# All late products in plain fp32: no split panels, `up` panels stationary, 16 slots for late panels

## The chip, the cores and the metric

One Trainium2 chip, a program on its 8 cores. The time is the device time in microseconds of the slowest core. Each core computes 64 of the 512 latent tokens of the output and repeats for itself the work that all tokens need (keys, values, the state chunks).

## The reference, cut to what matters

```python
SEQ, CTX_LEN, D_MODEL, SSM_WIDTH, FFN_HIDDEN = 512, 256, 1024, 512, 2816

def ssm_glu(y, w_glu):
    val, gate = jnp.split(jax.nn.gelu(y) @ w_glu, 2, axis=-1)
    return val * jax.nn.sigmoid(gate)

def merge_branches(a, s, gate_logits, w_out):
    ga, gs = jnp.split(gate_logits, N_BRANCH, axis=-1)
    return (jax.nn.sigmoid(ga) * a + jax.nn.sigmoid(gs) * s) @ w_out

def conv_ffn(h, p):
    u = dwconv3(h @ p["w_up"], p["conv_w"], p["conv_b"])
    val, gate = jnp.split(u, 2, axis=-1)
    return (jax.nn.silu(gate) * val) @ p["w_down"]

    # in hybrid_layer
    a_l = latent_attention(q_l, k_l, v_l, k_c, v_c) @ p["w_o_attn"]
    xs_f, xs_b = s5_states(u, p, xs_cf[:, -1], xs_cb[:, 0])
    s_l = ssm_glu(s5_readout(u, xs_f, xs_b, p), p["w_glu"])
    x = x + g1 * merge_branches(a_l, s_l, gl, p["w_out"])
    x = x + g2 * conv_ffn(modulate(rmsnorm(x, p["norm2_g"]), sh2, sc2), p)
```

All of it is float32. Ahead of this part stand the modulation vectors (`w_mod`), the input projection and the attention.

## The kernel before, in words

The program is written by hand, engine by engine, with semaphores; nothing reorders it. All weights come as 84 panels of at most 128x2048 floats (1 MB), in the order of `STREAM`, through one queue on SyncE (`load`, L557). `positions()` gives each panel a slot of SBUF; a slot is loaded again when the panel in it has been used (`used`, L472), and `GIVEN_BACK` is the order in which slots are expected to be free. The last 41 panels are the late ones: `glu` (4), `wout` (4), `up` (22), `down` (11). For them three ring slots (one of them taken out) and seven more (`LATE`, L69) are there, places that the state computation gives back one after another; `LATE` names the semaphore for each.

A core holds its 64 rows and one neighbour on either side (the convolution needs them), 66 in all. A product is made in `own_product` (L1721): the activations are stationary (128 x 66, transposed), the panel streams past in 256 or 512 columns, over 4 or 8 tiles of the contraction. For the late panels it takes three fp32r matmuls for each tile: upper part by upper part, lower by upper, upper by lower (`three`). So each late panel is split: `own_upper` (L532) writes its upper part (a copy to fp32r, on ScalarE, four of them on VectorE) into one of eight places `OWN_HI`, `own_lower` (L546) writes the rest over the panel itself (a subtraction, on GpSimd or VectorE). The strings `HI_BY` and `LO_BY` say who does it for which panel; in the `up` loop that is done `LEAD` = 7 panels ahead. The activations are split as well: `yT`, `mT`, `h2T`, `actT`.

The states come in four blocks of 8 groups. For each block VectorE turns, adds and scans `W`, makes the masks `SBD` and the local kernel `Kf`; SyncE stores `Kf` to DRAM and reads it back as `TTm` (8 transfers), and TensorE makes the block's output (`outputs(b)`). VectorE transposes it (`turn_outputs`), ScalarE applies GELU (`own_gelu`).

Then follow `glu` with sigmoid and gates, `merged` (turned by TensorE into `mT`), `wout`, the residual `x1`, and the second norm. The order of the norm is special here: `x1` is turned before it is scaled; the shift of the modulation is a 67th column of `h2T`; and `row_scale`, the inverse root, is only applied when the product of an `up` panel is read (`up_rows`, L1113). `turn_up` (L2044) turns this result `Usb` back with two small matmuls by `perm`, ScalarE and VectorE apply the three taps of the convolution (`conv_centre`, `conv_taps`), SiLU and product, VectorE splits the result into the two halves of `actT`. `down_product` (L2063) takes both halves as 128 stationary columns: rows 64 to 127 of its bank are added to rows 0 to 63 at the end (`fold`).

## Time and profile before

| | |
|---|---|
| time, median of 3 runs | 556.63 us (555.43 to 556.94) |
| profiled execution: span of the slowest core (7) | 555.4 us |
| spans of the eight cores | 547.2 to 555.4 us |
| TensorE matmuls / weight loads | 370.0 / 291.4 us, 2673 each |
| VectorE, GpSimd, ScalarE busy | 474.9, 378.0, 219.6 us |
| moved by the DMA engines | 97.89 MB, mean 176 GB/s |
| mean granted TensorE clock, die 0 / die 1 | 0.822 / 0.854 |

The span runs from the first to the last instruction of a core; the page gives no other time of the profiled execution. Its span lies 1.2 us below the median of the runs and within 0.1 us of the lowest. In the rows, PE is TensorE, PEld its weight loads, DVE VectorE, POOL GpSimd, ACT ScalarE, SPq the queue of SyncE. Behind the names of a matmul stand the stationary operand (128*66: partitions by columns) and the moving one (128x256). A product in plain fp32 shows as two matmul records, one in fp32r as one: eight contraction tiles of `gate` are x16. A merged row runs from the start of its first to the end of its last instruction; the ends of matmuls are modelled, so the pace is the distance between starts. Many small operations go through a helper and carry its line (L1164, L1699).

### The profile page before, as it was taken

What the parts mean: (1) busy time and instruction counts of PE and PEld (TensorE: products, weight loads), DVE (VectorE), ACT (ScalarE), POOL (GpSimd) and SP (SyncE); (2) the same over time, 40 slices, a digit from 0 to 9 for tenths busy, and PEclk for the clock granted to TensorE, in tenths of its full rate; (3) what the DMA queues carried; (4) which work ended last, traced back from release to release, by engine and by line L of the source; (5) the groups of instructions that cost most, each with busy time, mean ns of one, the idle gap of its engine ahead of it and who ended that gap; (6) DMA issues with size and microseconds to landing.
All of it is one profiled execution on the core that took longest, in us unless ns stands there. A gap on an engine that the chain in (4) does not pass through costs nothing.

```text
span 555.4 us, 7392 instructions; the slowest of 8 cores (547.2 to 555.4 us)
## 1 busy us (share of the span) xinstructions
PE 370.0 (67%) x2673; PEld 291.4 (52%) x2673; DVE 474.9 (86%) x754; ACT 219.6 (40%) x387; POOL 378.0 (68%) x370
## 2 busy tenths in 40 slices
PE   2178387996599508788604972828567867677984
PEld 0043386884476206457503850616567867666842
DVE  6484999989899996684999999795889889899996
ACT  2663225310342002447401733533347354545670
POOL 0496999999999998998996047385753727263431
PEclk9779698999699858999955998868778969697989
DMA  7997850798618704630101465764327629094630
GB/s 223 278 348 248 253 207 1 257 335 249 228 9 294 299 4 157 196 141 11 40 0 26 139 187 170 258 273 159 149 83 293 238 99 334 29 333 171 188 126 19
DMA packets 22229, 97.89 MB, mean 176 GB/s; under 512 B 3600, under 2 KB 8560, under 8 KB 12082
## 3 DMA queue, kind: packets, MB, share of 16 engines
q1 hardware_dynamic: 21250, 95.73, 51.4%
q10 hardware_dynamic: 944, 1.70, 0.8%
q8 instruction: 21, 0.34, 0.3%
q14 instruction: 14, 0.11, 0.1%
HBM read 95.09 MB, written 2.33 MB: 175 GB/s over the span
## 4 chain that ended last, share of the span: by engine, by line
DVE 37%; PE 13%; issue 6%; ACT 3%; DMA 1%; ACTq 0%; DVEq 0%
DVE ring_lo L550 5%; PE ps L1699 5%; DVE cv L1172 3%; DVE W L1548 3%; DVE actT L1164 3%; DVE actT L1662 3%; DVE s_sb L1164 3%; DVE W L1164 3%; DVE cv L1164 3%; DVE h2T_lo L1164 2%; DVE tmpA L1164 1%; ACT own_hi L542 1%; DMA ring<-in_panels 1%; PE ps L1925 1%; DVE tmpB L1164 1%
## 5 line engine op out<-in xcount | busy, mean ns | idle before, releaser
L550 POOL TENSOR_TENSOR ring_lo<-ring,own_hi 128x2048 fp32r<-128x2048 f32 x23 | 113.4, 4953 | 92.5 <-ACT own_hi L542 54.3
L542 ACT ACTIVATE own_hi<-ring 128x2048 fp32r<-128x2048 f32 x37 | 70.1, 1904 | 6.6 <-DMA ring<-in_panels 6.6
L1699 PE MATMUL ps<-own_hi,h2T_hi 128*67 128x256 f32 x176 | 54.3, 308 | 1.4 <-DVE h2T_lo L1164 1.4
L550 DVE TENSOR_TENSOR ring_lo<-ring,own_hi 128x2048 fp32r<-128x2048 f32 x18 | 53.2, 2964 | 0.1
L1699 PE MATMUL ps<-ring_lo,h2T_hi 128*67 128x256 f32 x176 | 53.2, 302 | 0.0
L1699 PE MATMUL ps<-own_hi,h2T_lo 128*67 128x256 f32 x176 | 52.8, 300 | 0.0
L1269 DVE SCALAR_TENSOR_TENSOR ring<-ring,c_row 128x1024 f32<-128x1024 f32 x32 | 43.0, 1358 | 3.5 <-DMA ring<-in_panels 2.9
L702 POOL TENSOR_TENSOR E<-E,zp 128x256 f32<-128x256 f32 (+5 forms) x56 | 40.0, 714 | 4.4
L1699 PE MATMUL ps<-ring,hoT 128*66 128x256 f32 (+1 forms) x160 | 35.9, 382 | 5.9 <-DMA ring<-in_panels 5.9
L1699 PE MATMUL ps<-ring,cs 128*2 128x256 f32 x80 | 22.5, 446 | 24.5 <-DMA ring<-in_panels 24.4
L1925 PE MATMUL ps<-CP,SBD 128*10 128x128 f32 x256 | 11.9, 346 | 38.3 <-DVE SBD L1164 38.3
L1129 ACT ACTIVATE cv<-ps,VEC 128x64 f32<-128x64 f32 x44 | 15.2, 398 | 45.9 <-DVE actT L1164 45.9
L2053 PE MATMUL ps<-perm,Usb 67*128 67x66 f32 x88 | 14.7, 296 | 28.1 <-DVE cv L1172 28.1
L1699 PEld LDWEIGHTS ps<-ring,hoT 128*66 128x66 f32 x160 | 22.7, 144 | 18.5 <-issue 8.3
L702 POOL TENSOR_TENSOR pt<-E,zp 128x256 f32<-128x256 f32 (+5 forms) x56 | 32.3, 576 | 0.0
L1172 DVE SCALAR_TENSOR_TENSOR cv<-ps,VEC,cv 128x64 f32<-128x64 f32 x88 | 22.8, 281 | 8.9 <-ACT cv L1129 7.3
L1925 PEld LDWEIGHTS ps<-CP,SBD 128*10 128x10 f32 x256 | 8.1, 114 | 41.1 <-DVE SBD L1164 39.6
L2053 PEld LDWEIGHTS ps<-perm,Usb 67*128 67x128 f32 x88 | 13.4, 217 | 29.4 <-ACT Usb L1120 22.4
L1699 PEld LDWEIGHTS ps<-own_hi,h2T_hi 128*67 128x67 f32 x176 | 27.3, 155 | 1.8 <-DVE h2T_lo L1164 1.8
L1699 PEld LDWEIGHTS ps<-ring,cs 128*2 128x2 f32 x80 | 7.4, 95 | 38.7 <-issue 16.9
L1699 PEld LDWEIGHTS ps<-ring_lo,h2T_hi 128*67 128x67 f32 x176 | 27.2, 154 | 0.0
L1699 PEld LDWEIGHTS ps<-own_hi,h2T_lo 128*67 128x67 f32 x176 | 27.0, 153 | 0.0
(311 smaller groups left out, 1240.7 us busy)
## 6 DMA issues: line engine op xcount, KB each, us to landing
ring<-in_panels SPq DMA_DIRECT2D x79, 1024.0 KB, 7.2
xall<-in_x SPq DMA_DIRECT2D x1, 2048.0 KB, 15.1
...
```

The costliest lines, as they stand in the source:

```text
L542: eng.activation(own_hi[OWN_HI_PLACE[s]][:, :], ring[SLOT[n]][:, :], ACT.Copy).then_inc(hi_made["A"], 1)
L550: eng.tensor_tensor(ring_lo[SLOT[n]][:, :], ring[SLOT[n]][:, :], own_hi[OWN_HI_PLACE[s]][:, :].bitcast(F32), ALU.subtract).then_inc(lo_mad ...
L702: ch(pool.tensor_tensor(o_, x_.to_broadcast(shape), y_.to_broadcast(shape), ALU.mult))
L1129: act.activation(cv[f % 2][:, v, :], bank[2 + f % 2][:, ROWS * v + 1:ROWS * v + 1 + OWN], ACT.Identity, scale=VEC[:, V_W1 + col:V_W1 + col ...
L1164: return V_.tensor_tensor(o_, x_, y_, op)
L1172: return V_.scalar_tensor_tensor(out=o_, in0=x_, scalar=s, in1=y_, op0=op0, op1=op1)
L1269: ins = V_.scalar_tensor_tensor(out=w[:, i, :] if last else vjunk[:, :], in0=w[:, i, :], scalar=1.0, in1=c_[:, :], op0=ALU.mult, op1=ALU.m ...
L1548: ch(V_.tensor_tensor_scan(w, r8[:, 16 * d + m:16 * d + m + 1].to_broadcast([P, NK]), w, 0.0, ALU.mult, ALU.add))
L1662: ch.step(V_.tensor_copy(actT[:, f, 0:OWN], cv[f % 2][:, 0, :]))
L1699: ins = pe.matmul(out_, w_, x_, start=(first and i == 0), stop=(last and i == len(wx) - 1))
L1925: pe.matmul(bank[Y_BANK[b]][32 * m:32 * m + WIN, P * g2:P * g2 + P], SBD[r][:, d, m, g2, :], CP_[b][:, r, d, m, GC * (1 - d):GC * (1 - d) ...
L2053: ins = pe.matmul(bank[2 + f % 2][:, ROWS * v:ROWS * v + ROWS], Usb[f % 3][:, P * v:P * v + P], perm[:, :], start=True, stop=True)
```

## The change

It takes all late products in plain fp32: `own_upper`, `own_lower`, `OWN_HI`, the activations' splits and the second column half of `actT` are gone. `glu` and `wout` keep their form (66 stationary columns) with one fp32 product for three. For `up` the roles are exchanged: a tile of the panel (128x128) is stationary, `h2T` (66 columns) moves, and the result comes out with the features on the partitions, so that `turn_up` and `Usb` go; the taps read the product's own bank. For that `h2T` must be complete before the product: `x1` is scaled by `row_scale` (`x1n`), turned with `perm`, multiplied by the gain, and `shiftT`, made by GpSimd from the shift and a mask of the columns, is added. `down` has 64 stationary columns and writes its two output halves to partitions 0 to 63 and 64 to 127 of one bank; there is no fold. Late panels have 16 slots, taken in turn: 14 places of the state computation and ring slots 0 and 2. Loads: one panel behind block 1, three behind block 2, one within block 3, the rest after it.

The core of the diff:

```diff
-LATE = ((197.375, "v_mm", 2), (181.25, "state_ready", 8), (138, "v_mm", 4), (24, "y_mm", 3), (32, "y_mm", 3),
-        (8, "state_ready", 16), (105, "yown_ready", 2))
+LATE = ((197.375, "v_mm", 2), (181.25, "state_ready", 8), (122, "u_group", 3 * NB), (130, "u_group", 3 * NB), (97, "v_mm", 3),
+        (113, "y_mm", 2), (138, "v_mm", 4), (24, "y_mm", 3), (32, "y_mm", 3), (8, "state_ready", 16),
+        (40, "y_mm", 4), (189.375, "y_mm", 4), (105, "yown_ready", 2), (173.25, "gelu_done", 6))
 SMALL = RING
 LATE_SLOTS = range(SMALL + 1, SMALL + 1 + len(LATE))
 N_SLOTS = SMALL + 1 + len(LATE)
 
+LATE_TURN = list(LATE_SLOTS)[:9] + [0, 2] + list(LATE_SLOTS)[9:]
...
-        s = min(slots, key=release)
+        s = LATE_TURN[(n - N_LATE) % len(LATE_TURN)] if n >= N_LATE else min(slots, key=release)
...
-HI_BY = "AAAA" + "AAAA" + ("AAAAD" * KF)[:KF] + "A" * (KF // 2)
-LO_BY = "PPPD" + "PPPD" + "PPPPD" + ("PDPDP" * KF)[:KF - 5] + ("DDP" * KF)[:KF // 2]
-LEAD = 7
...
                 if b == NB - 1:
-                    load(N_LATE + 2)
+                    load(N_LATE + 4)
                 sp.wait_ge(kf_out, 16 * b + 16)
                 if b:
                     sp.wait_ge(v_mm, b)
                 for j in range(L):
                     sp.dma_start(TTm[b % 2][GC * j:GC * j + GC, :, :],
                                  kf_dram[b].rearrange("(g c) m -> c g m", c=GC)[:, :, GC * j:GC * j + P]).then_inc(tt_in, 16)
-                if b in (1, 2):
-                    load(N_LATE + b - 1)
-            for n in range(N_LATE + 3, len(STREAM)):
+                if b == 1:
+                    load(N_LATE)
+                if b == 2:
+                    for i in range(1, 4):
+                        load(N_LATE + i)
+            for n in range(N_LATE + 5, len(STREAM)):
...
+            pool.wait_ge(mask_in, 16)
+            sh = [P, KD, ROWS]
+            pool.tensor_tensor(shiftT[:, :, :], modb[:, 24:32, 0, None].to_broadcast(sh), col_mask[:, None, :].to_broadcast(sh),
+                               ALU.mult).then_inc(shiftT_ready, 1)
+            pool.wait_ge(grow_mm, 1)
+            gate_diag(1)
...
+            ch.step(tt(row_scale[:, :], own_st[:, 14:15], row_mask[:, :], ALU.mult))
+            for j in range(2):
+                half = slice(512 * j, 512 * j + 512)
+                ts(x1n[:, half], x1[:, half], row_scale[:, 0:1]).then_inc(x1n_ready, 1)
+            V_.wait_ge(shiftT_ready, 1)
+            for j in range(2):
+                k = slice(4 * j, 4 * j + 4)
+                V_.wait_ge(x1_T, j + 1)
+                ch.step(tt(h2T[:, k, :], bank[j][:, 0:4 * ROWS].rearrange("p (k t) -> p k t", k=4),
+                           gain2[:, k, None].to_broadcast([P, 4, ROWS]), ALU.mult))
+                tt(h2T[:, k, :], h2T[:, k, :], shiftT[:, k, :], ALU.add).then_inc(h2_ready, 1)
...
-                ch.step(tt(cv[f % 2][:, 0, :], cv[f % 2][:, 0, :], sl[f % 2][:, :], ALU.mult))
-                ch.step(V_.tensor_copy(actT[:, f, 0:OWN], cv[f % 2][:, 0, :]))
-                tt(actT[:, f, OWN:], cv[f % 2][:, 0, :], actT[:, f, 0:OWN].bitcast(F32), ALU.subtract).then_inc(act_ready, 1)
-
-            def split_ahead(s):
-
-                if HI_BY[s] == "D":
-                    own_upper(V_, s)
-                if LO_BY[s] == "D":
-                    own_lower(V_, s)
+                tt(actT[:, f, :], cv[f % 2][:, 0, :], sl[f % 2][:, :], ALU.mult).then_inc(act_ready, 1)
...
-                if stage in OWN_SPLIT:
-                    hi, lo = own_parts(n, k_tiles)
-                    x_hi, x_lo = xT
-                    wx = [q_ for k in ks for q_ in three(x_hi[:, k, :], x_lo[:, k, :], hi[:, k, :], lo[:, k, :])]
-                    n_cols = PW // k_tiles
-                else:
-                    loaded(pe, n)
-                    w = ring[SLOT[n]][:, 0:width(n)].rearrange("p (k n) -> p k n", k=k_tiles)
-                    wx = [(xT[:, k, :], w[:, k, :]) for k in ks]
-                    n_cols = width(n) // k_tiles
-                ins = product(own_bank(stage, p)[0:rows, 0:n_cols], wx, first=opens, last=closes)
+                loaded(pe, n)
+                w = ring[SLOT[n]][:, 0:width(n)].rearrange("p (k n) -> p k n", k=k_tiles)
+                wx = [(xT[:, k, :], w[:, k, :]) for k in ks]
+                n_cols = width(n) // k_tiles
+                ins = product(own_bank(stage, p)[0:ROWS, 0:n_cols], wx, first=opens, last=closes)
...
+            for j in range(2):
+                pe.wait_ge(x1n_ready, j + 1)
+                for k in range(4):
+                    ins = pe.matmul(bank[j][:, ROWS * k:ROWS * k + ROWS], x1n[:, P * (4 * j + k):P * (4 * j + k) + P], perm[0:ROWS, :],
+                                    start=True, stop=True)
+                ins.then_inc(x1_T, 1)
+
+
+            def up_product(f):
+                n = N_OF["up"][f]
+                loaded(pe, n)
                 if f >= 2:
                     pe.wait_ge(cv_D, 2 * (f - 2) + 2)
+                w = ring[SLOT[n]][:, :].rearrange("p (k v n) -> p k v n", k=KD, v=2)
                 for v in range(2):
-                    ins = pe.matmul(bank[2 + f % 2][:, ROWS * v:ROWS * v + ROWS], Usb[f % 3][:, P * v:P * v + P], perm[:, :], start=True, stop=True)
-                ins.then_inc(up_T, 1)
-
-            for p in range(4):
-                pe.wait_ge(h2_lo, p + 1)
-                own_product("up", 0, (h2T_hi, h2T_lo), KD, range(2 * p, 2 * p + 2), ROWS + 1)
-            for f in range(1, KF):
-                own_product("up", f, (h2T_hi, h2T_lo), KD, rows=ROWS + 1)
-                turn_up(f - 1)
+                    for k in range(KD):
+                        if f == 0 and v == 0 and k % 4 == 0:
+                            pe.wait_ge(h2_ready, k // 4 + 1)
+                        ins = pe.matmul(own_bank("up", f)[:, ROWS * v:ROWS * v + ROWS], w[:, k, v, :], h2T[:, k, :],
+                                        start=k == 0, stop=k == KD - 1)
+                ins.then_inc(own_done, 1)
+
+            for f in range(KF):
+                up_product(f)
...
             def down_product(p):
-                w_hi, w_lo = own_parts(N_OF["down"][p], 2)
-                pe.wait_ge(act_ready, 2 * p + 2)
-
-                tiles = [(kk, half) for kk in range(2) for half in range(2)]
-                if p == KF // 2 - 1:
-                    tiles.sort(key=lambda tile: tile[1])
-                for kk, half in tiles:
-                    k, cols = 2 * p + kk, slice(512 * half, 512 * half + 512)
-
-                    both = (bank[4 + half][:, :], actT[:, k, :], w_hi[:, kk, cols])
-                    upper_ = (bank[4 + half][0:OWN, :], actT[:, k, 0:OWN], w_lo[:, kk, cols])
-                    if k == 0:
-                        pe.matmul(*both, start=True, stop=False)
-                    ins = pe.matmul(*upper_, start=False, stop=False)
-                    if k:
-                        ins = pe.matmul(*both, start=False, stop=k == KF - 1)
-                    if k == KF - 1:
-                        ins.then_inc(down_mm, 1)
-                    elif p < KF // 2 - 1 and (kk, half) == tiles[-1]:
-                        ins.then_inc(own_done, 1)
-
-            down_product(0)
-            turn_up(KF - 1)
-            for p in range(1, KF // 2):
+                loaded(pe, DOWN[p])
+                w = ring[SLOT[DOWN[p]]][:, :].rearrange("p (k n) -> p k n", k=2)
+                for kk in range(2):
+                    k = 2 * p + kk
+                    pe.wait_ge(act_ready, k + 1)
+                    for half in range(2):
+                        ins = pe.matmul(bank[4][OWN * half:OWN * half + OWN, :], actT[:, k, :], w[:, kk, 512 * half:512 * half + 512],
+                                        start=k == 0, stop=k == KF - 1)
+                ins.then_inc(down_mm if k == KF - 1 else own_done, 1)
+
+            for p in range(KF // 2):
                 down_product(p)
 
 
```

Three places in the built program's order.

SyncE around the last two blocks of the states. `ring_56` to `ring_69` are late places, `kf_scratch` is the store of a block's kernel, `TTm` its read-back. Before:

```order
L598 DMA kf_scratch<-Kf 128x240 [waits kf_ready]
L605 DMA TTm_213<-kf_scratch 16x8x128 [waits v_mm,kf_out]
L605 DMA TTm_213<-kf_scratch 16x8x128 x7
L565 DMA ring_57<-in_panels 128x2048 [waits state_ready]
L598 DMA kf_scratch<-Kf 128x240 [waits kf_ready]
L565 DMA ring_58<-in_panels 128x2048 [waits v_mm]
L605 DMA TTm_214<-kf_scratch 16x8x128 [waits v_mm,kf_out]
L605 DMA TTm_214<-kf_scratch 16x8x128 x7
L565 DMA ring_59<-in_panels 128x2048 [waits y_mm]
```

and with the change (the same places have other numbers for `TTm`):

```order
L554 DMA kf_scratch<-Kf 128x240 [waits kf_ready]
L561 DMA TTm_225<-kf_scratch 16x8x128 [waits v_mm,kf_out]
L561 DMA TTm_225<-kf_scratch 16x8x128 x7
L520 DMA ring_57<-in_panels 128x2048 [waits state_ready]
L520 DMA ring_58<-in_panels 128x2048 [waits u_group]
L520 DMA ring_59<-in_panels 128x2048 [waits u_group]
L554 DMA kf_scratch<-Kf 128x240 [waits kf_ready]
L520 DMA ring_60<-in_panels 128x2048 [waits v_mm]
L561 DMA TTm_226<-kf_scratch 16x8x128 [waits v_mm,kf_out]
L561 DMA TTm_226<-kf_scratch 16x8x128 x7
```

Three panels instead of one stand ahead of the last store of a kernel, and one, as before, between this store and the reads.

TensorE in the middle of `up`, before; `own_hi` and `ring_lo` are the two parts of a panel:

```order
...
L1699 MATMUL ps<-own_hi_234,h2T_lo 67x256
L2053 MATMUL ps<-perm,Usb_241 128x66 x2
L1699 MATMUL ps<-own_hi_235,h2T_hi 67x256
L1699 MATMUL ps<-ring_lo_71,h2T_hi 67x256
L1699 MATMUL ps<-own_hi_235,h2T_lo 67x256
L1699 MATMUL ps<-own_hi_235,h2T_hi 67x256
L1699 MATMUL ps<-ring_lo_71,h2T_hi 67x256
L1699 MATMUL ps<-own_hi_235,h2T_lo 67x256
...
```

with the change:

```order
L1918 MATMUL ps<-h2T,ring_66 128x66 x16
L1918 MATMUL ps<-h2T,ring_67 128x66 x16
L1918 MATMUL ps<-h2T,ring_68 128x66 x16
L1918 MATMUL ps<-h2T,ring_69 128x66 x16
L1918 MATMUL ps<-h2T,ring_56 128x66 x16
```

24 matmuls of 256 columns and two of 66 for each panel become 16 matmuls of 66 columns with the panel (`ring`) as the stationary operand; nothing stands between two panels.

TensorE in `down`, before:

```order
...
L2077 MATMUL ps<-ring_lo_70,actT 64x512
L2079 MATMUL ps<-own_hi_236,actT 128x512
L2077 MATMUL ps<-ring_lo_71,actT 64x512
L2079 MATMUL ps<-own_hi_237,actT 128x512
L2077 MATMUL ps<-ring_lo_71,actT 64x512
L2079 MATMUL ps<-own_hi_237,actT 128x512
...
```

with the change:

```order
L1932 MATMUL ps<-ring_68,actT 64x512 x4
L1932 MATMUL ps<-ring_69,actT 64x512 x4
L1932 MATMUL ps<-ring_56,actT 64x512 x4
L1932 MATMUL ps<-ring_57,actT 64x512 x4
L1932 MATMUL ps<-ring_58,actT 64x512 x4
```

Four matmuls for each contraction tile, half of them with 128 stationary columns, become two with 64 (a row of x4 is a panel with its two tiles).

## Rows read from the trace of the kernel before

**Rows 1.** The page, part 1: engine, busy us (share of the span) xinstructions.
```profile
PE 370.0 (67%) x2673; PEld 291.4 (52%) x2673; DVE 474.9 (86%) x754; ACT 219.6 (40%) x387; POOL 378.0 (68%) x370
```

**Rows 2.** Groups by line and form, 380:556: xcount | busy us, mean ns | idle before.
```profile
L550 POOL TENSOR_TENSOR ring_lo<-ring,own_hi 128x2048 fp32r<-128x2048 f32 x17 | 83.1, 4907 | 87.0 <-ACT own_hi L542 48.8 <-DVE own_hi L544 38.1
...
L542 ACT ACTIVATE own_hi<-ring 128x2048 fp32r<-128x2048 f32 x29 | 54.9, 1904 | 0.0
```

**Rows 3.** Timeline, DVE and POOL, 430:452: start us, us, engine line op.
```profile
434.02 13.60 POOL L550 TENSOR_TENSOR ring_lo<-ring,own_hi 128x2048 fp32r<-128x2048 f32 x3 [9.88 <-DVE own_hi L544]
...
438.76 4.46 DVE L1662 CAST actT<-cv 128x64 fp32r<-128x64 f32 x1
...
449.82 0.20 DVE L1662 CAST actT<-cv 128x64 fp32r<-128x64 f32 x1
```

**Rows 4.** Timeline, DVE and POOL, 310:350.
```profile
318.45 3.41 DVE L1543 TENSOR_TENSOR_SCAN W<-decay,W 128x768 f32<-128x768 f32 x2
...
321.59 1.96 POOL L829 TENSOR_TENSOR gdiag<-ident,modb 128x1024 f32<-128x1024 f32 x1 [20.94 <-issue]
...
328.40 14.91 POOL L550 TENSOR_TENSOR ring_lo<-ring,own_hi 128x2048 fp32r<-128x2048 f32 x3 [4.85 <-ACT own_hi L542]
...
330.19 3.56 DVE L1164 TENSOR_TENSOR W<-W,tmpA 128x768 f32<-128x768 f32 x1
...
338.98 7.60 DVE L1543 TENSOR_TENSOR_SCAN W<-decay,W 128x768 f32<-128x768 f32 x2
...
347.61 1.04 DVE L1164 TENSOR_TENSOR SBD<-tmpA,tmpB 64x80 f32<-64x80 f32 x4
```

**Rows 5.** Timeline, PE, 209:360.
```profile
223.65 3.64 PE L1699 MATMUL ps<-ring,hoT 128*66 128x256 f32 x16 [1.38 <-DMA ring<-in_panels]
...
325.51 1.06 PE L1925 MATMUL ps<-CP,SBD 128*10 128x128 f32 x32 [1.27 <-DVE SBD L1164]
...
330.31 7.08 PE L1699 MATMUL ps<-ring,oT 128*66 128x512 f32 x16 [2.43 <-DVE yturn L1500]
...
348.71 1.90 PE L1925 MATMUL ps<-CP,SBD 128*10 128x128 f32 x32 [11.31 <-DVE SBD L1164]
...
352.88 1.96 PE L1998 MATMUL ps<-gdiag,ones 128*66 128x128 f32 x16
```

**Rows 6.** Timeline, DVE, the chain of the norm.
```profile
413.78 0.15 DVE L1639 TENSOR_REDUCE own_st<-own_st 66x1 f32<-66x4 f32 x1
...
416.04 0.15 DVE L1164 TENSOR_TENSOR row_scale<-own_st,row_mask 66x1 f32<-66x1 f32 x1
```

**Rows 7.** Timeline, PEld (weight loads) and PE, 455:460.
```profile
455.34 0.53 PEld L2053 LDWEIGHTS ps<-perm,Usb 67*128 67x128 f32 x4
...
455.45 0.56 PE L2053 MATMUL ps<-perm,Usb 67*128 67x66 f32 x4
...
455.79 0.14 PEld L1699 LDWEIGHTS ps<-own_hi,h2T_hi 128*67 128x67 f32 x1
...
458.64 0.56 PE L2053 MATMUL ps<-perm,Usb 67*128 67x66 f32 x4
```

**Rows 8.** Timeline, PE, `U,Win` on alternate column halves.
```profile
322.75 0.83 PE L1988 MATMUL ps<-U,Win 128*64 128x96 f32 x16
...
323.41 0.83 PE L1988 MATMUL ps<-Ub,Win 128*64 128x96 f32 x16
```

**Rows 9.** Timeline, all engines, the end.
```profile
548.80 0.39 PE L2077 MATMUL ps<-ring_lo,actT 128*64 128x512 f32 x1
...
549.03 0.39 PE L2079 MATMUL ps<-own_hi,actT 128*128 128x512 f32 x1
...
552.25 0.55 SPq L612 DMA_DIRECT2D out_x<-ost  x1
```

**Rows 10.** Stretches, core 7: busy us by engine, then clock, DMA share, GB/s.
```profile
356.00:361.00 5.00, 4.95 (x22) 2.73 (x21) 4.97 (x5) 4.97 (x5) 4.36 (x2) 1.00 0.99 315
```

**Rows 11.** Stretches of cores 2, 0 and 7, same columns.
```profile
core 2: us, PE busy (x) PEld busy (x) DVE busy (x) ACT busy (x) POOL busy (x), PEclk, DMA share, GB/s
150.00:155.00 5.00, 5.00 (x20) 4.15 (x20) 4.71 (x10) 2.25 (x8) 4.69 (x7) 0.81 0.00 0
...
core 0: us, PE busy (x) PEld busy (x) DVE busy (x) ACT busy (x) POOL busy (x), PEclk, DMA share, GB/s
150.00:155.00 5.00, 5.00 (x26) 4.10 (x25) 5.00 (x10) 2.10 (x7) 4.68 (x6) 1.00 0.00 0
...
core 7: us, PE busy (x) PEld busy (x) DVE busy (x) ACT busy (x) POOL busy (x), PEclk, DMA share, GB/s
230.00:255.00 25.00, 20.62 (x186) 13.38 (x185) 19.19 (x51) 13.04 (x30) 23.28 (x34) 1.00 0.45 147
```

More of the change, by code:

```diff
@@ L73 @@
 N_SLOTS = SMALL + 1 + len(LATE)
+LATE_TURN = list(LATE_SLOTS)[:9] + [0, 2] + list(LATE_SLOTS)[9:]
 GIVEN_BACK = (("mod1", 2), ("mod1v", 2), ("mod1", 1), ("mod1v", 1), ("mod1", 2), ("ckv", 1), ("kr", 1), ("mod2", 11), ("u", 2),
               ("cq", 2), ("ukv", 1), ("uq", 2), ("gate", 5), ("mod2", 3), ("gate", 2), ("mod2", 1), ("gate", 1), ("mod2", 1),
-              ("late", 6), ("wo", 2), ("late", 1), ("glu", 4), ("wout", 4), ("up", KF), ("down", KF // 2))
+              ("wo", 2))
 LAST_MOD2 = [i for i, stage in enumerate(STREAM) if stage == "mod2"][-5:-3]
@@ L409, in build @@
         junk2 = at("junk2", 158, [ROWS, D])
-        actT = at("actT", 162, [P, KF, 2 * OWN], F32R)
-        fold = at("fold", 158, [2 * OWN, D // 2])
-        own_hi = [at(f"own_hi{i}", kb, [P, PW], F32R) for i, (kb, _, _, _) in enumerate(OWN_HI)]
+        actT = at("actT", 162, [P, KF, OWN])
         ost = at("ost", 66.5, [2 * OWN, D // 2])
-        Usb = [at(f"Usb{i}", 70.5 + i, [ROWS + 1, 256]) for i in range(3)]
         cv = [at(f"cv{i}", 73.5 + 0.5 * i, [P, 2, OWN]) for i in range(2)]
@@ L1676, in _ @@
                     conv_product(f - 1)
-                if f < KF:
-                    split_ahead(UP_S + f + LEAD)
-            for p in range(LEAD, KF // 2):
-                split_ahead(DOWN_S + p)
             V_.wait_ge(grow_ready, 5)
-            for half in range(2):
-                V_.wait_ge(fold_ready, half + 1)
-                at_ = slice(OWN * half, OWN * half + OWN)
-                ch(tt(ost[at_, :], bank[4 + half][at_, :], fold[at_, :], ALU.add))
-            ch.wait()
-            ch.step(tt(ost[:, :], ost[:, :], grow2[:, :], ALU.mult))
+            V_.wait_ge(down_mm, 1)
+            ch.step(tt(ost[:, :], bank[4][:, :], grow2[:, :], ALU.mult))
             tt(ost[:, :], ost[:, :], rest2[:, :], ALU.add).then_inc(ost_ready, 1)
```

208 lines of the change are left out of this document (46 added, 162 removed).

## The prediction

> **What bounds the kernel now.** I read the page's engine table first. VectorE is busy for 86% of the span and GpSimd for 68% [rows 1]; no engine is full, so the rest goes by stages. The groups by line and form, from 380 us to the end, say what those two do late in the program: GpSimd makes 17 lower parts at 4907 ns each, ScalarE 29 upper parts at 1904 ns [rows 2]. Then I read single stretches of the timeline, and here is the point of the case. VectorE's cast on 128x64 takes 0.20 us at 449.82. The same operation at 438.76 took 4.46 us, and in just that stretch GpSimd made three lower parts, 434.02 to 447.6 [rows 3]. VectorE stands still while GpSimd works on its panels. While it does, ScalarE and TensorE wait for it, and TensorE's clock falls. The same thing happens ahead of the late products: the last block of the state computation adds and scans `W` from 330.19 to 346.6, at 3.56 us for the first add and 7.60 for the scans, where the block before needed 3.41 us for its scans; GpSimd's three lower parts lie on it, 328.40 to 343.3 [rows 4]. So the late program is bound by the splitting (its own time, and what it holds up on VectorE), and not by TensorE or by the transfers.
>
> **What the change takes away.** All 41 late panels lose both parts; every `h2T`, `yT`, `mT` and `actT` split goes with them, and so does the fold of the two output rows. VectorE keeps, per `up` panel, four taps and one product, ScalarE two centres and a SiLU, each operation of 0.2 to 0.4 us where nothing holds it up. Both lie beside TensorE. From there I count TensorE's work at rates of like operations in the trace. A plain fp32 product is recorded as two matmuls.
>
> **The sum, on core 7.**
> 1. State block. `W` starts at 330.19 as before. Two adds as wide as the scans' operand (1.8 us), the scans (3.4 us), then small products and the masks, from the scans' end at 346.6 to 348.65 (2.1 us), end it at 337.5 instead of 348.65 [rows 4]. TensorE's `wo`, 16 records of 442 ns from 330.31, ends at 337.4 [rows 5], so it doesn't set this. One cost is added: the order of SP puts three panels (before: one) in front of the last kernel store, and the `TTm` reads wait for that store. Issued at 319, three panels at about 3.3 us each (below) are in at 329 to 330, the store behind them, a fourth panel, then the reads: some 336.5. I price it at 0 because `SBD` is only ready at 337.5; if this cover fails it costs up to 3 us. GpSimd's new `shiftT` (half the elements of a `gdiag`, 1.96 us at 321.59 [rows 4]) can hold VectorE for 1 us; I take 1.
> 2. `outputs(3)` on a clock that hasn't fallen: two halves like that at 325.51, 1.1 us each, and the gate rows, 16 records in 1.96 us with 0.2 of it overlapping [rows 5]. `glu` starts at 341.4.
> 3. `glu`: 32 records of 512 columns at 442 ns = 14.2 us, plus a turn of 0.5. `wout`: 64 records of 256 columns at 228 ns (3.64 us for 16 [rows 5]) = 14.6 us, plus 2 us of waiting for the two copies of `mT`, which stand behind the last sigmoid on ScalarE. End 372.7.
> 4. Norm. It now stands whole between `wout` and `up`: the chain of small operations, 413.78 to 416.2, is 2.4 us [rows 6]; ahead of it come the residual and the square, behind it the scaling, the turn by eight records and two operations on `h2T`. These seven steps at 0.4 to 0.9 us are an estimate of 4.6 us, 7 in all. Before, the scale was applied after the product, so that this chain lay beside `up`. `up` starts at 379.7.
> 5. `up`: 22 x 16 x 2 = 704 records with 128 stationary and only 66 moving columns. The one shape like it is the turn of `Usb` (67x128 stationary, 66 moving): four weight loads from 455.34, the next at 455.79, so 112.5 ns each [rows 7]. The other bound is the load of `U,Win`: a record with 64 stationary columns every 41 ns, so 83 for 128 [rows 8]. The bounds are 58 and 79.2 us. I take 112.5, the row of the same shape; 1.5 us go to a clock that fell in step 4. End 460.4. Before, a panel with its turn took 3.19 us (455.45 to 458.64 [rows 7]); now 3.6 us. So this edit makes TensorE slower by itself.
> 6. `down`: 22 x 2 x 2 = 88 records of 512 columns. `U,Win` also alternates between the two column halves: 16 records of 96 columns take 0.66 us, 41 ns each, half of what 96 columns would cost at the rate of the 512-column row (442 x 96/512 = 83) [rows 5, 8]. So 88 x 221 ns = 19.5 us; without the overlap 38.9. I take the first. Before it was 88 records at 0.23, 548.80 to 549.03 [rows 9]. End 479.9.
> 7. End. From the last matmul's end (549.42) to the span's end took 6.0 us; one fold and one addition less leave 5.0 [rows 9]. 484.9, and with the 1 us of step 1, 486.
>
> **Transfers.** A core with its queues full moved 315 GB/s, with the share of the engines at 0.99 [rows 10]: 3.33 us for a panel of 1 MB. Panels 5 to 40 start at 334 and land at one per 3.33 us, the last at 456. TensorE wants `down`'s first at 460 and its last at 478. With 16 slots, `up`'s panels 16 on wait for `up` 0 on to be given back; transfers reach them at 397 + 3.33k, the slots come free at 383.5 + 3.6k. So the transfers are hidden with some 20 us to spare, and would set an end of 456 + 2 + 5 = 463 if TensorE were faster.
>
> 486 against the span of 555.4 is 69.4 us less. The three runs shown have a median of 556.63, 1.2 us above that span, and I carry this along: **487 us**.
>
> [...] In the trace a load of 128 columns and a matmul together come every 112.5 ns [rows 7], though the load alone is recorded at some 190: loads run ahead beside matmuls. [...]
>
> **Rivals.**
> - *The clock of dense stretches.* Core 2 ran at a granted clock of 0.81 from 150 to 155 with TensorE busy throughout, core 0 at 1.00 in the same stretch: 20 matmuls against 26 [rows 11]. The change makes one dense stretch of 130 us on all eight cores. At 0.81 the 127.5 us of steps 3, 5 and 6 cost up to 23% more: 29 us (516) if a core runs all of it so, 20 us (507) for two thirds. For it: the stretch is the densest of the program. Against it: core 0 was as busy then and had 1.00. [...] Chance 0.2.
> - *The loads are faster than I take them.* At 83 ns `up` ends at 439, at 95 ns at 448; then the last transfers decide, or `down`: the end is 463 to 473. For it: `U,Win` [rows 8]. Against it: its halves of 64 columns may load side by side. Chance 0.15.
> - *Loads don't run ahead in a long run.* Each of 704 records costs the matmul's 55 ns more (66/96 of the 83 above is 57): +39 us, 526. Chance 0.04.
> - *The halves of `down` don't overlap* at 512 columns: +19.4 us, 506. Chance 0.05.
> - *Slower than before.* [...] Chance 0.03.
> - *The change doesn't do what it says*, for instance because the early panels or `TTm` come late by 10 us or more: some 497 to 500, inside the range. Chance 0.03.
>
> **How the numbers follow.** The forecast, TensorE-bound with a clock mostly at 1.00, has 0.5: 476 to 497 by its own roundings (5 us in the rates, 3 in step 1, 3 in step 4). The range of 8 in 10 reaches to the rivals on either side: from 463, the end that the transfers set, to 512, the slower clock for most of the stretch. Outside lie half of the clock's upper end, the loads that don't run ahead, and the half clock. A measurement of this kernel can tell 0.3%, some 1.7 us, from no change; nothing but the half clock ends there or above: faster 0.96, the same 0.01, slower 0.03.
>
> **What would show it right or wrong.** GpSimd nearly empty after 345 us and no VectorE operation on 128x64 above 1 us (steps 1, 5). `W`'s last scans at 1.7 us each, `outputs(3)` near 338. A pace of 3.6 us for a panel of `up`: 2.9 would be the second rival, 5.3 the third, and 7 the half clock. `down` at 1.8 us a panel, 3.5 without overlap. TensorE waiting for `ring<-in_panels` in `up` or `down` would make the account of the transfers wrong; a TensorE that is idle for over 10% between 341 and the end would make the forecast wrong altogether.

## The result, and the profile after

The changed kernel takes **560.01 us** (median of 4 runs, 559.03 to 561.24) against 556.52 us (555.43 to 556.94) for the kernel before: ratio 1.0068, 95% interval 1.0048 to 1.0089. The forecast was 487 us, range 463 to 512. It is slower by a little where I expected 69 us less. In some executions some of the cores show a lower clock than the others (0.82 to 0.85 on die 0 and 0.90 to 0.91 on die 1 in the 506.9 us of e8); the times below leave these out (in e1 three of five, 493.4 to 503.0 us; in e4 one of two, 501.5; in e2, e8 and e12 one each, 505.1, 506.9 and 496.3), except in e9, where the cores part by the effect that is studied.

The page of the changed kernel, the head, the engines, the slices of the clock and the first two groups. The slowest core is now core 5, with a span of 556.5 us:

```profile
span 556.5 us, 7233 instructions; the slowest of 8 cores (549.6 to 556.5 us)
...
PE 437.2 (79%) x2721; PEld 347.3 (62%) x2721; DVE 329.4 (59%) x678; ACT 142.6 (26%) x320; POOL 265.4 (48%) x348
...
PEclk9789698999699658899956989995555555555589
...
L1918 PE MATMUL ps<-h2T,ring 128*128 128x66 f32 x704 | 150.4, 421 | 0.0
L1918 PEld LDWEIGHTS ps<-h2T,ring 128*128 128x128 f32 x704 | 150.3, 333 | 0.0
```

VectorE went from 474.9 to 329.4 us, GpSimd from 378.0 to 265.4, ScalarE from 219.6 to 142.6 [rows 1]. The splitting is gone as foreseen. But TensorE has 67 us more, and eleven slices in a row of its clock, from 380 us on, read 5. One line holds nearly all of it: `up`, 704 records, 150 us where step 5 had 79.2 and 1.5.

TensorE's timeline from the last state block to `up` (start, us, engine, line; in brackets the idle time before and what ended it):

```profile
330.31 7.08 PE L1578 MATMUL ps<-ring,oT 128*66 128x512 f32 x16 [0.76 <-DVE yturn L1421]
339.15 1.06 PE L1790 MATMUL ps<-CP,SBD 128*10 128x128 f32 x32 [1.75 <-DMA TTm<-kf_scratch]
...
341.45 1.96 PE L1863 MATMUL ps<-gdiag,ones 128*66 128x128 f32 x16
343.25 10.46 PE L1578 MATMUL ps<-ring,yT 128*66 128x512 f32 x24
...
360.82 12.30 PE L1578 MATMUL ps<-ring,mT 128*66 128x256 f32 x56 [0.48 <-ACT mT L1034]
372.96 1.91 PE L1863 MATMUL ps<-gdiag,ones 128*66 128x128 f32 x16
377.61 3.68 PE L1903 MATMUL ps<-perm,x1n 66*128 66x66 f32 x16 [2.74 <-DVE x1n L1089]
381.08 5.33 PE L1918 MATMUL ps<-h2T,ring 128*128 128x66 f32 x24
```

Up to 381 the forecast holds within 2 us: `glu` starts at 343.25 (341.4 said), the gate rows behind `wout` at 372.96 (372.7), `up` at 381.1 (379.7). `outputs(3)` waits 1.75 us for the `TTm` transfer. VectorE's timeline shows the last state block unhindered, where the scans had needed 7.60 us [rows 4]:

```profile
332.00 3.41 DVE L1464 TENSOR_TENSOR_SCAN W<-decay,W 128x768 f32<-128x768 f32 x2
...
336.45 1.04 DVE L1085 TENSOR_TENSOR SBD<-tmpA,tmpB 64x80 f32<-64x80 f32 x4
```

The chain that ended last gives the rest, its last two pieces:

```profile
381.29 150.19 PE ps L1918 x704
531.48 20.29 PE ps L1932 x88
```

150.19 / 704 is 213 ns a record. The stretches of core 5 say at which clock (columns as in [rows 11]):

```profile
365.00:375.00 10.00, 9.87 (x54) 6.75 (x52) 2.85 (x9) 1.62 (x7) 0.00 (x0) 1.00 0.99 341
375.00:380.00 5.00, 2.39 (x11) 2.40 (x12) 2.88 (x14) 1.08 (x2) 0.00 (x0) 0.69 1.01 342
380.00:460.00 80.00, 80.00 (x377) 80.00 (x377) 14.32 (x58) 10.55 (x33) 0.00 (x0) 0.50 0.61 219
460.00:530.00 70.00, 70.00 (x331) 70.00 (x330) 11.76 (x50) 8.45 (x30) 0.00 (x0) 0.50 0.27 93
530.00:535.00 5.00, 5.00 (x19) 2.46 (x21) 1.40 (x6) 2.25 (x6) 0.00 (x0) 0.61 0.00 0
535.00:552.00 17.00, 16.73 (x78) 5.19 (x74) 0.15 (x1) 0.00 (x0) 0.00 (x0) 1.00 0.00 0
```

The granted clock falls between 375 and 380 and stays at 0.50 for all of `up`, though TensorE and its weight loads fill every microsecond of it. On this core it falls in the 2.74 us of idle time in the norm. On cores 0 and 3 it falls only behind this wait, while the turn of `x1n` runs (core 0: 1.00 until its turn starts at 376.0, then 0.63 from 376 to 378). It returns within the first 5 us of `down`, 64 stationary and 512 moving columns. All eight cores run `up` at 0.50, their mean clocks over the whole program are 0.768 to 0.781. So nobody waits: not for transfers (their share sinks to 0.27), not for VectorE. TensorE is busy at a granted clock of 0.50, and a busy share of 1.00 hides it; only the clock column shows it.

The difference to the 485.9 us that the forecast gives for the span is 70.6 us: `up` +69.5 (150.2 against 80.7), its later start +0.6, `down` +0.8 (its first microseconds still at 0.50), the end -0.3.

### The profile page after: what moved, and what is told of

Its sections match the earlier page's. It is cut to its first block, busy times and chain, and to the rows that moved or that the text cites. A ratio compares the mean times of both kernels' runs of the same rounds, so it can differ in the third digit from the quotient of the medians.

```text
span 556.5 us, 7233 instructions; the slowest of 8 cores (549.6 to 556.5 us)
## 1 busy us (share of the span) xinstructions
PE 437.2 (79%) x2721; PEld 347.3 (62%) x2721; DVE 329.4 (59%) x678; ACT 142.6 (26%) x320; POOL 265.4 (48%) x348
## 4 chain that ended last, share of the span: by engine, by line
PE 43%; DVE 12%; DMA 3%; issue 2%; ACT 1%; SPq 1%; DVEq 0%
PE ps L1918 27%; PE ps L1578 8%; PE ps L1932 4%; DVE W L1469 4%; DVE W L1085 2%; DMA ring<-in_panels 2%; DVE tmpA L1085 1%; DVE tmpB L1085 1%; DMA kf_scratch<-Kf 1%; PE ps L1746 1%; PE ps L1735 1%; DVE smx L1374 1%; PE ps L1903 1%; DVE W L1464 1%; DMA TTm<-kf_scratch 1%
## 5 line engine op out<-in xcount | busy, mean ns | idle before, releaser
L1918 PE MATMUL ps<-h2T,ring 128*128 128x66 f32 x704 | 150.4, 421 | 0.0
L1918 PEld LDWEIGHTS ps<-h2T,ring 128*128 128x128 f32 x704 | 150.3, 333 | 0.0
L1578 PE MATMUL ps<-kv_hi,h_hi 128*128 128x288 f32 x48 | 15.2, 317 | 11.7 <-DVE h_lo L1085 11.7
L788 POOL TENSOR_TENSOR gdiag<-ident,modb 128x1024 f32<-128x1024 f32 x2 | 3.9, 1934 | 42.4 <-issue 22.6
L1578 PE MATMUL ps<-w_hi,h_hi 128*128 128x512 f32 x48 | 19.6, 408 | 3.1 <-DVE ring_lo L492 3.1
L1932 PE MATMUL ps<-ring,actT 128*64 128x512 f32 x88 | 20.3, 623 | 0.0
L1469 DVE TENSOR_TENSOR_SCAN W<-r,W 128x96 f32<-128x96 f32 x16 | 20.1, 1328 | 0.0
L1578 PE MATMUL ps<-ring_lo,h_hi 128*128 128x512 f32 x48 | 19.4, 404 | 0.0
L728 POOL TENSOR_TENSOR E<-E,pt 128x256 f32<-128x256 f32 (+5 forms) x28 | 18.3, 654 | 2.2
L1578 PE MATMUL ps<-w_hi,h_lo 128*128 128x512 f32 x48 | 19.2, 401 | 0.0
L735 POOL TENSOR_TENSOR E<-E,pt 128x256 f32<-128x256 f32 (+5 forms) x28 | 18.0, 642 | 2.2
```

Of the source, the lines that this page charges most:

```text
L728: ch(pool.tensor_tensor(e[0][:, :, :, new], e[0][:, :, :, new], t1, ALU.subtract))
L735: ins = pool.tensor_tensor(e[1][:, :, :, new], e[1][:, :, :, new], t1, ALU.add)
L1469: ch(V_.tensor_tensor_scan(w, r8[:, 16 * d + m:16 * d + m + 1].to_broadcast([P, NK]), w, 0.0, ALU.mult, ALU.add))
L1578: ins = pe.matmul(out_, w_, x_, start=(first and i == 0), stop=(last and i == len(wx) - 1))
L1918: ins = pe.matmul(own_bank("up", f)[:, ROWS * v:ROWS * v + ROWS], w[:, k, v, :], h2T[:, k, :], start=k == 0, stop=k == KD - 1)
L1932: ins = pe.matmul(bank[4][OWN * half:OWN * half + OWN, :], actT[:, k, :], w[:, kk, 512 * half:512 * half + 512], start=k == 0, stop=k == K ...
```

## The experiments

Two theories at the start. **A**: the form of `up` (128 stationary columns to load for 66 that move) by itself holds the clock at 0.50. **B**: the clock falls in the idle time ahead of `up`, and nothing in the late program brings it back. The kernel before ran beside each group of runs, with medians of 557.7 us (e1 to e4), 556.8 (e5 to e8), 556.0 (e9, e10) and 555.5 (e11, e12).

**e1, the form of `up` alone undone.** The activations are stationary again (66 columns), the panel moves with 256, one plain fp32 product, `Usb` and its turn back.

```diff
-                        ins = pe.matmul(own_bank("up", f)[:, ROWS * v:ROWS * v + ROWS], w[:, k, v, :], h2T[:, k, :],
-                                        start=k == 0, stop=k == KD - 1)
...
+            for f in range(1, KF):
+                own_product("up", f, h2T, KD)
+                turn_up(f - 1)
```

> The change with `up` alone taken back to the form with 66 stationary and 256 moving columns, in plain fp32 (16 records of 228 ns a panel, and a turn of two small matmuls). Theory A (the shape of `up`, 66 moving columns behind a load of 128, keeps TensorE at a granted clock of 0.50): the clock is 1.00 in `up`, a panel takes 3.8 to 3.9 us, `up` 85 us in place of 150, time 495. Theory B (the clock fell in the norm's idle time ahead of `up` and doesn't come back while TensorE is busy, whatever the shape): 0.50 as well, 7.5 us a panel, 575 or more. Theory C (any fp32 work of this length on eight cores is held at a low clock): as B.

Measured: 485.6 us (485.4 and 485.8). The clock of its slowest core, 6:

```profile
376.00:378.00 2.00, 2.00 (x15) 2.00 (x16) 1.09 (x3) 0.00 (x0) 0.00 (x0) 0.79 1.08 356
378.00:380.00 2.00, 2.00 (x7) 1.25 (x7) 0.90 (x3) 0.00 (x0) 0.00 (x0) 0.50 0.97 344
380.00:470.00 90.00, 90.00 (x439) 55.14 (x439) 26.06 (x110) 27.13 (x91) 0.00 (x0) 0.98 0.77 262
```

It falls in the norm here too, and comes back in the first panels. A panel with its turn takes 3.58 us. So B is out as it stood, and the gain of the change is in leaving out the splits: all of the change but the new form of `up` takes 72 us off (557.7 to 485.6).

**e2, the same form with twice the moving columns.** Each matmul streams `h2T` twice (132 columns), into a bank half of which nobody reads; the stationary panel stays.

```diff
-                        ins = pe.matmul(own_bank("up", f)[:, ROWS * v:ROWS * v + ROWS], w[:, k, v, :], h2T[:, k, :],
+                        ins = pe.matmul(own_bank("up", f)[:, 2 * ROWS * v:2 * ROWS * v + 2 * ROWS].rearrange("p (a t) -> p a t", a=2), w[:, k, v, :],
+                                        h2T[:, k, None, :].to_broadcast([P, 2, ROWS]), ...
```

> The change, but each `up` matmul streams `h2T` twice, 132 columns in place of 66; the second 66 go to columns that nothing reads. Theory A: more work, less time: the clock rises to 1.00, a record takes 110 to 117 ns, `up` 77 to 82 us, time 487 to 493. Theories B and C: the clock stays at 0.50 and a record takes 220 ns, `up` 155 us, time 565.

Measured: 508.15 us (505.55 to 508.54, 3 runs), ratio 0.9106 (0.9055 to 0.9158). More work, 52 us less time than the changed kernel. The group and a stretch, of cores 1 and 5:

```profile
L1918 PE MATMUL ps<-h2T,ring 128*128 128x132 f32 x704 | 95.8, 310 | 0.0
...
395.00:450.00 55.00, 55.00 (x409) 55.00 (x408) 15.29 (x65) 10.78 (x39) 0.00 (x0) 0.81 0.86 296
```

The clock rises out of 0.50 (core 1: 0.50 from 378 to 382, 1.00 from 384 to 388), then all eight cores settle at 0.81 from 395 on. 95.8 us for 704 is 136 ns, and 136 x 0.81 is 110: at one clock 132 moving columns cost what 66 do (112 ns, e4). So the moving columns don't set the pace at these widths; that the load of the 128 stationary ones does is likely, but no run varied their number alone. The 0.81 does not come with every long dense stretch: e5 has 1.00 for `up` at 66 columns on all eight cores, e1 has 1.00 from 400 to 460 at 256, and e3 has 1.00 from 472 to 488 at the very width of 132. What brought it in e2 stays open.

**e3, four widths in one run.** 66 moving columns for panels 0 to 4, 80 for 5 to 9, 99 for 10 to 15, 132 for 16 to 21; what lies beyond 66 isn't read.

```diff
-                        ins = pe.matmul(own_bank("up", f)[:, ROWS * v:ROWS * v + ROWS], w[:, k, v, :], h2T[:, k, :],
+                        ins = pe.matmul(own_bank("up", f)[:, 2 * ROWS * v:2 * ROWS * v + (66, 80, 99, 132)[(f >= 5) + (f >= 10) + (f >= 16)]], w[:, k, v, :], ...
```

> The change with 66 moving columns in the first five `up` panels, 80 in the next five, 99 in the next six and 132 in the last six (the surplus columns are read by nothing). Theory A: the granted clock is 0.50 with 66 columns and 1.00 with 132, and the ladder shows at which of these widths it changes; the pace goes from 213 ns a record to 107 to 117. Theories B and C: 213 to 220 ns and 0.50 on all steps.

Measured: 522.64 us (one run). Core 5, whose panel 10 begins at about 445:

```profile
440.00:450.00 10.00, 10.00 (x49) 10.00 (x48) 1.40 (x7) 0.84 (x3) 0.00 (x0) 0.50 0.49 197
450.00:452.00 2.00, 2.00 (x15) 2.00 (x14) 0.00 (x0) 0.37 (x2) 0.00 (x0) 0.71 0.00 0
452.00:454.00 2.00, 2.00 (x21) 2.00 (x19) 1.18 (x5) 0.48 (x3) 0.00 (x0) 1.00 0.61 152
```

66 and 80 columns leave the clock at 0.50; in the 99 it comes back, on this core some 6 us after their start, and on all eight by 460. The 192 records of 132 columns behind them take 21.8 us at 1.00, 114 ns each.

**e4, the idle time filled.** Five matmuls of 512 columns (`mT` against itself, into a bank that nobody reads) in the waits ahead of `up`, and ten between panels 10 and 11. `up` is untouched.

```diff
+            def dense(n):
+                for _ in range(n):
+                    pe.matmul(bank[5][0:ROWS, :], mT[:, 0, :], mT[:, :, :].rearrange("p k t -> p (k t)")[:, 0:512], start=True, stop=True)
+
+            dense(3)
             for j in range(2):
                 pe.wait_ge(x1n_ready, j + 1)
...
+            dense(2)
...
+                if f == 11:
+                    dense(10)
```

> The change with five dense matmuls (512 columns, result unread) in the waiting time ahead of `up`, and ten more (some 9 us) between panels 10 and 11. Theory A: `up` starts at 1.00 and 107 to 113 ns a record, falls to 0.50 within its first panels, rises in the dense block and falls again; time within 8 us of the change's. Theory B: after the dense block the clock stays at 1.00 and the second half of `up` takes 39 us in place of 75; time 525 or less.

Measured: 493.32 us (one run). TensorE of the slowest core:

```profile
376.20 2.00 PE L1908 MATMUL ps<-perm,x1n 66*128 66x66 f32 x16 [0.17 <-DVE x1n L1089]
378.03 1.88 PE L1902 MATMUL ps<-mT 128*66 128x512 f32 x4
379.75 39.42 PE L1925 MATMUL ps<-h2T,ring 128*128 128x66 f32 x352
419.01 8.75 PE L1902 MATMUL ps<-mT 128*66 128x512 f32 x20
```

The clock is 1.00 all the way, and 352 records take 39.42 us: 112 ns, the price of step 5. A is out too, and so is the C of the expectations above (any fp32 work of this length is held low), by e1 already. What is left is **both together**, which is called C from here on: idle time lets the clock fall, and `up`'s form then leaves it where it is.

**e5, only the five ahead of `up`; e6, only the ten in the middle.** They divide e4, and ask whether the form loses the clock by and by.

> Five matmuls of 512 columns (three ahead of the turn of x1n, two behind it), whose result nobody reads, lie in the waits ahead of up; the ten between panels 10 and 11 of the run before are left out. Theory (the clock falls while TensorE idles in the norm; the form of up with 66 moving columns does not bring it back, but does not lose it either): granted clock 1.00 from 373 to the end, up 704 records of 112 ns, 79 us, span 480 to 483 where the run with the ten had 490.8, time 486 to 491. Rival (the form loses the clock by and by, and the ten matmuls in the middle held it up): 1.00 for a part of up, then 0.50 and 213 ns for the rest; each panel run so costs 1.6 us more, 500 to 560.

> Nothing ahead of up, ten matmuls of 512 columns between panels 10 and 11. Theory: panels 0 to 10 at granted clock 0.50 and 213 ns for a record (75 us), the ten matmuls bring the clock back in some 5 to 12 us, panels 11 to 21 at 1.00 and 112 ns (39.4 us): up's stretch of 123 to 127 us in place of 150, time 529 to 536. Rival (what a stretch gets is decided at its start, or up at 66 columns holds 1.00 only where it has never fallen): 0.50 again soon behind the ten, time 560 to 568.

Measured: e5 487.28 us (485.75 to 488.97, 6 runs), ratio 0.8729 (0.8685 to 0.8773); the clock is 1.00 on all eight cores from 384 to 455. `up` on the slowest core, 2, the group and its last full stretch:

```profile
L1925 PE MATMUL ps<-h2T,ring 128*128 128x66 f32 x704 | 78.7, 275 | 0.0
...
440.00:460.00 20.00, 20.00 (x182) 20.00 (x180) 6.10 (x26) 5.07 (x18) 0.00 (x0) 1.00 0.60 215
```

e6 533.36 us (one run). Core 2 of e6:

```profile
439.76 18.77 PE L1922 MATMUL ps<-h2T,ring 128*128 128x66 f32 x87
458.33 10.29 PE L1902 MATMUL ps<-mT 128*66 128x512 f32 x20
468.45 31.82 PE L1922 MATMUL ps<-h2T,ring 128*128 128x66 f32 x284
```

87 records in 18.6 us, 214 ns, before the block; 284 in 31.7 us, 112 ns, behind it. The clock of this core is back some 3 us into the block (0.50 up to 461, 1.00 from 462). C holds in both: in these runs the form keeps whichever level it is given.

**e7, GpSimd at work again.** e5 with 20 unread products of GpSimd from panel 4 on, to test the first sentence of the prediction.

```diff
+            pool.wait_ge(own_done, OWN_RANK[N_OF["up"][4]] + 1)
+            for i in range(20):
+                ins = pool.tensor_tensor(gdiag[:, :, :], ident[:, None, :].to_broadcast([P, KD, P]), ident[:, None, :].to_broadcast([P, KD, P]), ALU.mult)
```

> The kernel with the five matmuls ahead of up, and GpSimd makes 20 unread products of 128x1024, 1.9 us each, from up's panel 4 on, in place of idling. It tests the prediction's first sentence on what bounds the kernel (VectorE stands still while GpSimd works). Theory: in that stretch of some 40 us VectorE's product actT<-cv,sl, whose operands are all in SBUF, goes from about 0.2 to 1 or 2 us; its taps, which read PSUM, stay at 0.2 to 0.4; TensorE does not wait, since it has a panel of 1.8 us pace in hand, and the time is within 3 us of the run without. Rival (GpSimd costs VectorE nothing, the 4.46 us of the kernel before had another reason, as the type fp32r): the product stays at 0.2 us.

Measured: 488.67 us (one run, e5 has 487.28). VectorE by form while GpSimd worked (403 to 440), then from 442:

```profile
L1100 DVE SCALAR_TENSOR_TENSOR cv<-ps,VEC,cv 128x64 f32<-128x64 f32 x44 | 11.5, 282 | 18.4 <-ACT cv L1067 17.7
L1092 DVE TENSOR_TENSOR actT<-cv,sl 128x64 f32<-128x64 f32 x11 | 10.3, 936 | 0.0
...
L1092 DVE TENSOR_TENSOR actT<-cv,sl 128x64 f32<-128x64 f32 x8 | 1.7, 217 | 0.2 <-ACT sl L1072 0.2
```

The product with both inputs in SBUF goes from 217 to 936 ns (up to 1807, nearly one GpSimd operation of 1.9 us); the taps, which read PSUM, stay at 282. GpSimd does hold VectorE up, but not all of it, as my sentence had it. The cast of the kernel before was held up with a single input, which lies in SBUF (4.46 us against 0.20 [rows 3]). What else sets apart the operations that are held up, no run shows. At one panel per 3.6 us the hold-up costs no time that this run shows.

**e8, the order of the loads.** e5 with two late panels, not three, ahead of the last store of the kernel, and none between it and the `TTm` reads.

```diff
-                if b == NB - 1:
-                    load(N_LATE + 4)
...
-                    for i in range(1, 4):
+                    for i in range(1, 3):
...
-            for n in range(N_LATE + 5, len(STREAM)):
+            for n in range(N_LATE + 3, len(STREAM)):
```

> The five matmuls ahead of up, and SyncE sends two late panels in place of three ahead of the last store of the kernel and none between this store and the TTm reads. Theory (prediction's step 1: the cover of TTm failed by 1.75 us, TensorE waited for the transfer at 339.15): TTm lands 3 to 5 us earlier, outputs(3) starts at 337.4 to 338 behind wo, the time is 1 to 2 us lower than with the five matmuls alone; the panels of glu may land later, and glu may then wait for its first. Rival (the panels taken back are missed by glu or wout): the same time or up to 3 us more.

Measured: 485.29 us (484.20 to 487.94, 5 runs), ratio 0.8700 (0.8656 to 0.8745). The medians differ by 2.0 us, but the intervals of e5 and e8 overlap. The traces are clearer, the slowest core of e5, then of e8:

```profile
340.52 1.90 PE L1790 MATMUL ps<-CP,SBD 128*10 128x128 f32 x32 [3.33 <-DMA TTm<-kf_scratch]
```

```profile
330.41 8.78 PE L1576 MATMUL ps<-ring,oT 128*66 128x512 f32 x16 [2.43 <-DVE yturn L1419]
339.12 1.06 PE L1788 MATMUL ps<-CP,SBD 128*10 128x128 f32 x32
```

The wait is gone; `wo` took 8.78 us in place of 7.08 on this core and ate part of it.

**e9, only the three ahead of the turn of `x1n`; e10, only the two behind it.** Both on e8.

> The kernel with the loads moved, but only the three matmuls ahead of the turn of x1n; the two behind it are left out. Theory (the clock falls in the 2.7 us of idle ahead of the turn, and up keeps what level it starts at): the clock is 1.00 in the turn, the small wait behind it does not lower it, up runs 112 ns a record, time 484 to 487, as with all five. Rival (the wait between the turn and up counts as well): the turn at 1.00, then 0.50 in up, up's stretch of 150 us, time 555 to 560.

> The kernel with the loads moved, but only the two matmuls behind the turn of x1n. Theory: the clock has fallen before them, in the 2.7 us ahead of the turn, and two matmuls of 512 columns are little beside the ten that took 5 us to bring it back: 0.50 and 213 ns for all of up, 150 us, time 555 to 561. Rival (what stands directly ahead of up decides): 1.00 in up, time 485 to 488.

Measured: e9 554.91 us (553.7 to 564.15, 8 runs), e10 487.01 us (one run). In both runs the rival's numbers came and not mine, in e9 on the cores that decide the time, so that part of my theory fell. In the profiled execution of e9 five cores have spans of 547 to 552 us and three (1, 3, 4) of 480 to 482. In the eight executions it is two to six cores that lose the 70 us, each time others, and each of the eight cores is among them at least once. Core 0, whose turn still ran at 1.00:

```profile
372.67 2.00 PE L1906 MATMUL ps<-perm,x1n 66*128 66x66 f32 x16 [0.16 <-DVE x1n L1087]
374.93 11.35 PE L1922 MATMUL ps<-h2T,ring 128*128 128x66 f32 x59 [0.26 <-DVE h2T L1083]
...
376.00:378.00 2.00, 2.00 (x15) 2.00 (x13) 0.00 (x0) 0.00 (x0) 0.00 (x0) 0.64 1.01 360
```

Its clock is 1.00 to 376, 0.64 from 376 to 378, then 0.50 to the end of `up`. It fell inside `up`, with no idle time near it but 0.16 and 0.26 us. The three cores that kept 1.00 have the same two gaps, so the gaps alone don't decide. In e10 it had fallen, and core 4 shows what the two matmuls did (clock in the third figure from the end):

```profile
378.00:380.00 2.00, 2.00 (x7) 1.31 (x7) 1.21 (x3) 0.00 (x0) 0.00 (x0) 0.50 1.03 373
...
382.00:384.00 2.00, 2.00 (x14) 1.75 (x13) 0.00 (x0) 0.00 (x0) 0.00 (x0) 0.73 1.04 348
384.00:388.00 4.00, 4.00 (x38) 4.00 (x37) 0.82 (x4) 0.70 (x2) 0.00 (x0) 1.00 0.99 338
```

By the mean of 0.73 the clock rose near 383.1, when `up` had just begun (382.25), and it stayed. So what stands directly ahead of `up` counts for more here than the long wait before.

**e11, one wait in the middle of `up`; e12, three matmuls ahead of the turn and one behind.** e11 is e8 with one edit, e12 is e8 with one matmul less.

```diff
+                if f == 11:
+                    pe.wait_ge(cv_D, 2 * (f - 1) + 2)
```

```diff
-            dense(2)
+            dense(1)
```

> The kernel with the loads moved and all five matmuls, whose clock was 1.00 in all of up; but once, ahead of panel 11, TensorE waits for the taps of panel 10 to be through (some 1.8 us of idle). It tests whether a bare wait is what loses the clock, away from the norm and its small operations. Theory (an idle stretch lowers it, and up's form does not bring it back): panels 0 to 10 at 1.00 and 112 ns, panels 11 to 21 at 0.50 and 213 ns, which is 352 x 0.101 = 36 us more, and the wait: time 520 to 526. Rival (1.8 us is too little, or up brings it back from there): only the wait is lost, time 486 to 490.

> Three matmuls of 512 columns ahead of the turn of x1n and one behind it, where three and none left five cores of eight at 0.50 in up, and fell with TensorE almost without a break. Theory 1 (those cores fell over the 0.26 us of idle between the turn and up together with the turn's small matmuls; one matmul closes it): 1.00 in all of up on all eight cores, time 485 to 488. Theory 2 (what counts is how much dense work lies directly ahead of up, and one is too little): some cores at 0.50 again, the slowest core decides, time 552 to 558.

Measured: e11 525.39 us (one run). Slowest core, timeline and stretches:

```profile
421.04 19.34 PE L1925 MATMUL ps<-h2T,ring 128*128 128x66 f32 x92 [2.03 <-DVE cv L1091]
...
384.00:418.00 34.00, 34.00 (x307) 34.00 (x306) 11.72 (x49) 9.02 (x29) 0.00 (x0) 1.00 1.00 345
...
440.00:480.00 40.00, 40.00 (x189) 40.00 (x189) 7.05 (x30) 5.07 (x18) 0.00 (x0) 0.50 0.31 110
```

One wait of 2.03 us costs some 40 us (against e8), and all eight cores fall. That is C shown away from the norm. e12: 482.26 us (481.78 to 483.16, 3 runs), ratio 0.8665 (0.8616 to 0.8714), 1.00 in `up` on all eight cores, the lowest median of all kernels here. Against e8, which ran on another chip, the intervals overlap; I don't call it faster than that.

## Why the prediction was wrong

**The step that failed is step 5**, `up`: "79.2 us", and "1.5 us go to a clock that fell in step 4". The price of a record was right, 112.5 ns said and 112 measured at 1.00 (e4, e5, e6). The 1.5 us were wrong: they took for granted that a fallen clock comes back in the new form. It didn't in 704 records, and 213 ns each make 150.2 us where the two terms have 80.7. The case that came true is the fifth rival, to which I gave 0.03, the half clock: a panel of `up` takes 6.8 us, and 7 was its mark. The 79 us of step 5 taken twice would have made 566; measured are 560, mostly since 213 is 1.9 times 112.5 and not twice. The form alone is not enough for it: the same 66 columns keep 1.00 where they start with it (e5).

Three readings of the trace of before stood against it, and all were thin. The 25 us of equally short matmuls at 1.00, from 230 to 255, were a stretch with 13.38 us of weight loads [rows 11]; `up` has its loads busy for all of it. That the clock fell where TensorE had been idle was true (0.50 from 349 to 352, behind the 11.31 us of idle time [rows 5]), and step 4 itself puts such an idle time directly ahead of `up`; I used it as an argument against the half clock instead of as its first half. And nothing in the trace of before showed a clock *returning* in a form like `up`'s: the turn of `Usb` was four records at a time between matmuls of 256 columns. e1, e2 and e3 show that this return depends on the form, e11 that one wait is enough for the fall.

The other points, in their order:
- **What bounded the kernel before** (the splitting): right in size. After the cast of 4.46 us and the subtraction of 4.45 behind it TensorE waits 7.7 us for VectorE's taps, and its clock, 1.00 to 444, is 0.59 from 444 to 448 and 0.50 from 448 to 455. e1 has the old form without splits, and 485.6 us. That VectorE "stands still" is too much (e7): the operations that read SBUF alone are held up, the taps, which also read PSUM, are not.
- **Step 1**: `SBD` was ready at 337.49, 337.5 said; the 1 us taken for `shiftT` didn't show. The cover of `TTm`, priced at 0, failed: 1.75 us in the changed kernel, 3.33 in e5, 4.28 in e7, against "up to 3 us". The mistake was to count a transfer queue to within 1 us.
- **Steps 2, 3**: within 2 us. `glu` starts 1.85 us late, and from there to the gate rows it takes 29.7, said 31.3; that the two errors cancel to 0.3 us is luck. **Step 4**: 8.1 us, said 7. **Step 6**: 20.3, and 19.1 at 1.00, said 19.5; the two halves of `down` overlap. **Step 7**: 4.7, said 5.0.
- **Loads that don't run ahead** (526 us): a load and its matmul together take 112 ns over 704 records at 1.00 (e5), and with twice the columns 114 (e3). If they added up, 66 more columns would show in full. All these loads are 128x128, so each fills the same 128 partitions, and they overlap with the matmuls: from 384 to 455 e5 has matmuls and loads both busy for 71.0 of 71 us.
- **The slower clock of dense stretches** (0.2): not in the traces of this form. 0.81 came on all cores with 132 columns in e2, but not with 66 (e5, 1.00), and not with 132 in e3 (1.00).
- **The transfers**: hidden; no idle time of TensorE ended by a panel from 341 on.

e5, e8, e10 and e12 land at 482.3 to 487.3, about the 487 that the forecast gave for a clock at 1.00. Exchanging the roles in `up` bought nothing by itself: a panel takes 3.58 us at 1.00 in the new form (78.7 us for 22, e5) and in the old one with its turn (e1), and e1's 485.6 us is no longer than e5's 487.3. What it brought was a form that doesn't recover its clock.

**What stays open.** Why five cores fell in e9 and three did not. All eight have the 0.26 us between turn and `up` and the turn's small matmuls before it, and others fall in each execution, so something that changes from one execution to the next, such as the moment at which a core gets there, must take part; which, no run shows. e12 closes the gap and adds dense work at once, and so doesn't tell these two apart. Which other forms bring the clock back or leave it was not tried beyond the five widths above, all of them with plain fp32.
